# A streaming-encoder block: the input projection ahead of the second norm's row, and attention's heads in pairs

**Trace summary.** One profiled execution on the slowest core, in us unless ns is written; L12 is line 12 of the kernel. 1 busy time (PEld: TensorE's weight loads), 2 busy tenths in 40 slices (PEclk: granted clock), 3 DMA queues, 4 the chain that ended last, 5 costly groups with the idle time before them and its releaser, 6 DMA issues.

```text
span 1057.5 us, 11316 instructions
## 1 busy us (share of the span) xinstructions
PE 993.2 (94%) x4595; PEld 421.6 (40%) x4595; DVE 214.3 (20%) x479; ACT 129.3 (12%) x200; POOL 8.6 (1%) x27
## 2 busy tenths in 40 slices
PE   8999999999999999999999989899999989898996
PEld 6684534343433333333333333333334333333333
DVE  2134421112111111111212111111112121111104
ACT  2452200101010001010101000010001010010002
POOL 0001000000000000000000000000000000000000
PEclk9999999999999999999999999999999999999999
DMA  9955379999999999999999999999999999999992
GB/s 326 409 231 195 143 317 420 414 404 428 428 427 426 429 429 429 428 428 430 428 429 428 428 429 428 428 428 429 429 429 428 426 431 429 428 428 428 430 429 115
DMA packets 37826, 418.43 MB, mean 396 GB/s; under 512 B 4600, under 2 KB 5136, under 8 KB 10160
## 3 DMA queue, kind: packets, MB, share of 16 engines
q1 hardware_dynamic: 36320, 417.35, 93.8%
q10 hardware_dynamic: 1488, 0.82, 0.3%
HBM read 417.10 MB, written 1.05 MB: 395 GB/s over the span
## 4 chain that ended last, share of the span: by engine, by line
PE 59%; DMA 32%; DVE 4%; issue 2%; ACT 2%; ACTq 0%; DVEq 0%; SPq 0%
PE bank L942 58%; DMA ring<-in_w_gate_up_dram 32%; DVE area L831 1%; DVE area L828 1%; PE bank L1281 1%; DVE area L781 1%; DMA area<-in_norm_g_dram 1%; DVE area L835 1%; ACT area L526 0%; DVE sel L598 0%; PE bank L965 0%; DVE xn L920 0%; ACT area L447 0%; ACT area L445 0%; ACT area L443 0%
## 5 line engine op out<-in xcount | busy, mean ns | idle before, releaser
L942 PE MATMUL bank<-ring,area 128*64 128x512 f32 (+1 forms) x3088 | 701.2, 597 | 36.8 <-DMA ring<-in_w_gate_up_dram 30.4
L942 PEld LDWEIGHTS bank<-ring,area 128*64 128x64 f32 (+1 forms) x3088 | 220.9, 138 | 484.8 <-issue 410.5
L825 DVE TENSOR_SCALAR area<-bank 128x512 f32<-128x512 f32 x32 | 22.1, 692 | 472.9 <-PE bank L942 472.9
L524 ACT ACTIVATE area<-area 128x512 f32<-128x512 f32 x32 | 20.2, 630 | 503.9 <-DVE area L825 503.9
L942 PE MATMUL bank<-masks,xn 128*128 128x128 f32 x544 | 73.0, 288 | 1.0 <-issue 0.2
L942 PEld LDWEIGHTS bank<-masks,xn 128*128 128x128 f32 x544 | 66.7, 196 | 17.9 <-issue 14.1
L840 DVE COPY wide<-bank 64x512 f32<-64x512 f32 x32 | 22.2, 694 | 205.6 <-PE bank L942 205.6
L529 ACT ACTIVATE wide<-bank 64x512 f32<-64x512 f32 x32 | 18.9, 590 | 254.7 <-PE bank L942 254.7
L942 PE MATMUL bank<-area,ring 128*128 128x256 f32 x192 | 42.0, 380 | 0.3 <-DVE area L616 0.3
L942 PEld LDWEIGHTS bank<-area,ring 128*128 128x128 f32 x192 | 36.3, 190 | 5.4 <-DVE area L616 0.6
L942 PE MATMUL bank<-bias,sel 64*128 64x512 f32 x128 | 37.2, 641 | 0.0
(11 more groups left out here) (137 smaller groups left out, 289.4 us busy)
## 6 DMA issues: line engine op xcount, KB each, us to landing
ring<-in_w_gate_up_dram SPq DMA_DIRECT2D x112, 2048.0 KB, 31.7
ring<-in_w_down_dram SPq DMA_DIRECT2D x56, 2048.0 KB, 35.3
ring<-in_w_gate_up_dram SPq DMA_DIRECT2D x28, 1024.0 KB, 12.5
ring<-in_w_down_dram SPq DMA_DIRECT2D x14, 1024.0 KB, 11.9
ring<-in_w_in_dram SPq DMA_DIRECT2D x8, 512.0 KB, 10.1
ring<-in_w_in_dram SPq DMA_DIRECT2D x4, 1024.0 KB, 18.5
ring<-in_w_out_dram SPq DMA_DIRECT2D x4, 1024.0 KB, 16.9
area<-in_w_gate_up_dram SPq DMA_DIRECT2D x4, 1024.0 KB, 8.1
```

The source lines that it names most:

```text
L524: a.activation(sig, gatec, ACT.Sigmoid, scale=ALPHA).then_inc(sig_ok, 1)
L825: v.tensor_scalar(gatec, gbank[:], LIMIT, None, ALU.min).then_inc(gc, 1)
L942: return t.matmul(o, l, r, start=start, stop=stop, skip_group_check=True)
```

**Timings so far.**

| what | before |
|---|---|
| median of 3 runs (lowest, highest) | 1057.35 us (1056.17, 1058.25) |
| the profiled execution: its time, its span | 1059.32 us, 1057.5 us |
| TensorE matmuls busy | 993.2 us, 94% |
| VectorE, ScalarE busy | 214.3 us, 129.3 us |
| the chain that ended last | TensorE 59%, DMA 32%, VectorE 4% |
| experts' matmuls (TensorE, 128x512 form) | x3088, busy 701.2 us, of them waiting for weights 30.4 us before |
| HBM read | 417.10 MB, 395 GB/s over the span |

**Computes.**

```python
h = rms_norm(x, norm1_g)
q, k, v, u = split(h @ w_in)                    # 1024 -> 3*512 + 512
sb = stick_breaking_attention(q, k, v)          # 8 heads of 64, log space:
#   log_keep = log_sigmoid(-z) where key < query, else 0
#   after    = reverse cumulative sum of log_keep over keys - log_keep
#   a        = exp(log_sigmoid(z) + after) where key < query, else 0;  out = a @ v
sb = rms_norm per head(sb, sb_norm_g)
pool = multiscale_pool(u, w_pool, pool_scale)   # trailing means over 2, 4, 8, 16 frames
x = x + concat(sb, pool) @ w_out
h2 = rms_norm(x, norm2_g)
# top 4 of 32 experts by h2 @ w_router + b_router, softmax of the four logits as gates
x = x + sum over chosen experts of gate * (clamped SwiGLU(h2 @ w_gate_up + b) @ w_down + b)
out = rms_norm(x, final_norm_g)
```

**Patch.** The second norm's row is no longer waited for with the other gains; it is transposed in the middle of the Q and K projection, and the second half's first gain multiply is cut in two. ScalarE takes the absolute values and exponentials of two pairs of heads and then their two logarithms. In the scores and the values TensorE alternates between a pair's two heads. One of the per-head mean squares moves into the U projection, and three of the warming matmuls go.

```diff
-            keep_warm(20)
-            for i in range(4):
+            keep_warm(17)
+            for i in range(3):
                 pe.wait_ge(vecs_in[i], 16)
             pe.wait_ge(consts, 5)
-            t.transpose(bank[0][:, 0:16], vecs[:], ident[0:16, 0:16])
-            for s in range(2):
-                m = t.transpose(bank[0][:, 16 + s:24:2], g2rows[:, s::2], ident[0:4, 0:4])
-            m.then_inc(vec_t, 1)
+            t.transpose(bank[0][:, 0:16], vecs[:], ident[0:16, 0:16]).then_inc(vec_t, 1)
+            def turn_g2():
+                pe.wait_ge(vecs_in[3], 16)
+                for s in range(2):
+                    m = t.transpose(bank[4][:, s:8:2], g2rows[:, s::2], ident[0:4, 0:4])
+                m.then_inc(vec_t, 1)
...
-            pe.wait_ge(tr_c, 2)
             for k in range(KD):
+                if k < 4 and k % 2 == 0:
+                    pe.wait_ge(g1_c, 2 + k // 2)
                 if k == 4:
+                    turn_g2()
                     pe.wait_ge(tr_a, 8)
...
-            for tt in range(TT):
-                normalise(tt, tt + 1, 2 + tt)
+            normalise(0, 1, 2)
             dve.wait_ge(vec_t, 1)
-            v.tensor_copy(vecT[:], bank[0][:, 0:24]).then_inc(vec_c, 1)
+            v.tensor_copy(vecT[:, 0:16], bank[0][:, 0:16]).then_inc(vec_c, 1)
+            normalise(1, 2, 3)
             dve.wait_ge(vec_c, 1)
-            for tt in range(TT):
-                gained(2 * tt + 1, tt, 0, hT, G1)
+            def first_half(tt, k, n):
+                dve.wait_ge(tr, 2 * tt + 1)
+                v.tensor_tensor(
+                    hT[:, k:k + n, tt * P:(tt + 1) * P],
+                    bank[4 + 2 * tt][:, k * P:(k + n) * P].rearrange("p (k t) -> p k t", k=n),
+                    G1[:, k:k + n].unsqueeze(2).to_broadcast([P, n, P]), ALU.mult).then_inc(g1_c, 1)
+            first_half(0, 0, 4)
+            first_half(1, 0, 2)
+            first_half(1, 2, 2)
+            dve.wait_ge(vec_t, 2)
+            v.tensor_copy(G2, bank[4][:, 0:8]).then_inc(vec_c, 1)
...
-            softplus_tail(0)
-            softplus_tail(1)
+            softplus_exp(0)
+            softplus_exp(1)
+            softplus_log(0)
+            softplus_log(1)
...
             square_out(0)
-            softplus_tail(2)
+            softplus_exp(2)
+            softplus_exp(3)
             square_out(1)
-            softplus_tail(3)
+            softplus_log(2)
+            softplus_log(3)
...
+                zb = [bank[2 * (j % 2) + h] for h in range(2)]
+                q = [qkT[h * HD:(h + 1) * HD, j, :] for h in range(2)]
+                kk = [qkT[h * HD:(h + 1) * HD, NPAIR + j, :] for h in range(2)]
                 for h in range(2):
-                    mm(zb[:, 0:S], kk[:, 0:P], q, start=True)
-                    m = mm(zb[:, S:S + P], kk[:, P:S], q[:, P:S])
+                    mm(zb[h][:, 0:S], kk[h][:, 0:P], q[h], start=True)
+                for h in range(2):
+                    m = mm(zb[h][:, S:S + P], kk[h][:, P:S], q[h][:, P:S])
...
                 for h in range(2):
-                    mm(ob[:, 0:S], vtok[:, 0, hd:hd + HD], wt[:, 0:S], start=True)
-                    m = mm(ob[:, P:S], vtok[:, 1, hd:hd + HD], wt[:, S:S + P], stop=True)
+                    mm(ob[h][:, 0:S], vtok[:, 0, hd[h]:hd[h] + HD], aw[j % 2][:, h, 0:S], start=True)
+                for h in range(2):
+                    m = mm(ob[h][:, P:S], vtok[:, 1, hd[h]:hd[h] + HD], aw[j % 2][:, h, S:S + P],
+                           stop=True)
...
-            project_u(1)
+            project_u(1, range(0, 5))
             mean_squares(1)
+            project_u(1, range(5, KD))
```

More of the change, by code:

```diff
@@ L204, in build @@
         consts, ones_c, pool_c, iota_f, edge_c = map(sem, ("consts", "ones_c", "pool_c", "iota_f", "edge_c"))
-        vec_t, vec_c = sem("vec_t"), sem("vec_c")
+        vec_t, vec_c, g1_c = sem("vec_t"), sem("vec_c"), sem("g1_c")
         warm = sem("warm")
@@ L433, in _, with softplus_exp @@
                              scale=float(HD) ** -0.5).then_inc(q_c, 1)
-            def softplus_tail(j):
+            def softplus_exp(j):
                 t = lw[j % 2]
@@ L445, in softplus_tail, with softplus_log @@
                 a.activation(t[:], t[:], ACT.Exp, scale=-1.0).then_inc(t2, 1)
+            def softplus_log(j):
+                t = lw[j % 2]
                 act.wait_ge(t2, j + 1)
@@ L677, in pool_mix @@
                                        op0=ALU.mult, op1=ALU.subtract).then_inc(mix_ok, 1)
+            dve.wait_ge(vec_c, 2)
             dve.wait_ge(wrouter_in, 16)
@@ L987, in project_v @@
                 for k in steps:
+                    if k == 0:
+                        pe.wait_ge(vec_c, 2)
                     if k % 4 == 0:
@@ L994, in project_v, with project_u @@
                     m.then_inc(v_ok, 1)
-            def project_u(b):
-                for k in range(KD):
+            def project_u(b, steps=range(KD)):
+                for k in steps:
                     if b == 0 and k % 4 == 0:
@@ L1004, in project_u @@
                                start=(k == 0 and c % 2 == 0), stop=(k == KD - 1 and c % 2 == 1))
-                m.then_inc(u_ok, 1)
+                if k == KD - 1:
+                    m.then_inc(u_ok, 1)
             def scores(j):
@@ L1011, in scores @@
                     pe.wait_ge(a_exp, 2 * j - 2)
+                zb = [bank[2 * (j % 2) + h] for h in range(2)]
+                q = [qkT[h * HD:(h + 1) * HD, j, :] for h in range(2)]
+                kk = [qkT[h * HD:(h + 1) * HD, NPAIR + j, :] for h in range(2)]
                 for h in range(2):
-                    zb = bank[2 * (j % 2) + h]
-                    q = qkT[h * HD:(h + 1) * HD, j, :]
-                    kk = qkT[h * HD:(h + 1) * HD, NPAIR + j, :]
-                    mm(zb[:, 0:S], kk[:, 0:P], q, start=True)
-                    m = mm(zb[:, S:S + P], kk[:, P:S], q[:, P:S])
+                    mm(zb[h][:, 0:S], kk[h][:, 0:P], q[h], start=True)
+                for h in range(2):
+                    m = mm(zb[h][:, S:S + P], kk[h][:, P:S], q[h][:, P:S])
                 m.then_inc(z_ok, 1)
@@ L1034, in values @@
                     pe.wait_ge(o_c, j - 1)
+                ob = [bank[4 + j % 2][h * HD:(h + 1) * HD, :] for h in range(2)]
+                hd = [(2 * j + h) * HD for h in range(2)]
                 for h in range(2):
-                    hd = (2 * j + h) * HD
-                    ob = bank[4 + j % 2][h * HD:(h + 1) * HD, :]
-                    wt = aw[j % 2][:, h, :]
-                    mm(ob[:, 0:S], vtok[:, 0, hd:hd + HD], wt[:, 0:S], start=True)
-                    m = mm(ob[:, P:S], vtok[:, 1, hd:hd + HD], wt[:, S:S + P], stop=True)
+                    mm(ob[h][:, 0:S], vtok[:, 0, hd[h]:hd[h] + HD], aw[j % 2][:, h, 0:S], start=True)
+                for h in range(2):
+                    m = mm(ob[h][:, P:S], vtok[:, 1, hd[h]:hd[h] + HD], aw[j % 2][:, h, S:S + P],
+                           stop=True)
                 m.then_inc(o_ok, 1)
@@ L1125, in logits @@
                     if tt == 0 and k % 4 == 0:
-                        pe.wait_ge(tr_c, 3 + k // 4)
+                        pe.wait_ge(tr_c, 1 + k // 4)
                     elif k == 0:
-                        pe.wait_ge(tr_c, 5)
+                        pe.wait_ge(tr_c, 3)
                     elif k == 4:
@@ L1321, in _ @@
                 pe.wait_ge(n_acc, 4)
-                pe.wait_ge(tr_c, 9)
+                pe.wait_ge(tr_c, 7)
                 def all_tokens(i, r, first):
```

**Effect.** About level: a run takes 0.27% less time than it did.

| what | before | after |
|---|---|---|
| median | 1057.35 us (1055.69 to 1059.26, 9 runs) | 1054.5 us (1054.0 to 1055.38, 9 runs) |
| the profiled execution: its time, its span | 1059.32 us, 1057.5 us | 1054.5 us, 1052.8 us |
| TensorE matmuls busy | 993.2 us | 992.1 us |
| VectorE, ScalarE busy | 214.3 us, 129.3 us | 214.2 us, 124.2 us |
| ScalarE's instructions | 200 | 196 |

The ratio is 0.9973 (95% interval 0.9963 to 0.9982): 2.85 us faster, where 6.0 us were forecast. The two traces lie further apart than the medians, 4.7 us by their spans; the traced execution of before took 1059.32 us, longer than each of its nine timed ones.

What follows compares the result with a forecast made beforehand. TensorE's chain of waits was taken to bind from 11.87 to 68 us and from 83 us, full transfer engines from about 140 us; 2.2 + 2.0 + 1.2 + 0.6 = 6.0 us gave 1051.3 us, range 1047.5 to 1055.0.

Steps and rivals of the forecast that it cites:

- A microsecond of TensorE ahead of the experts is a microsecond of the end: Whole kernel: TensorE's gains before 140 us start the full transfer stretch earlier and come off the end nearly one for one.
- The table loads: Second half of attention: two ScalarE loads of 1.28 us go, third pair's weights come about 2.0 us earlier; 2.0 us.
- The clock: Around the 2.13 us wait in attention's second half: clock 0.83 cost 1.7 us; closing the gap returns 1.2 us.
- The opening: Kernel start: without waiting for the second norm's row, the projection starts at about 9.7 instead of 11.87 us; 2.2 us.
- A late landing of the other gains: Opening: no row shows how early the other small rows land, so its term could be 0 to 2.8 us.
- The heads by turns: Attention's scores and values: alternating heads brings 99 ns per 192 columns towards 85; 0.9 us over 64 records, 0.6 counted.
- The way to the other side: Opening and before the experts: late small rows delay the projection a microsecond, clock falls at a new gap; 1058.5 us; slower 0.04.

**Why the forecast had the right sign and less than half the size.**

**What moved the time.** The change takes 2.85 us off (1057.35 to 1054.5 us, ratio 0.9973, interval 0.9963 to 0.9982), and most of it comes from the third pair of heads. With exponentials, then logarithms, taken for two pairs at a time, two table loads of 1.28 us leave ScalarE's chain, and TensorE goes from that pair's sums to its values in 4.21 us instead of 5.97: 1.76 us. With this part alone the kernel took 1055.11 us beside 1057.75 (the unchanged kernel itself came out at 1055.78 and 1057.75 us in that session, so the 1.76 us rest on the traces). With one load put back into the changed kernel, the wait ahead of those values grew from 0.53 to 2.05 us and the time from 1054.03 to 1056.66 us. The new opening adds 1.15 us at the end of the Q and K projection, averaged over four traces with it and four without, and the heads by turns 0.25 us. That makes 3.2 us, beside 2.85 us measured first and 3.6 us (interval 2.1 to 4.8) in a second session. Of the 6.0 us forecast, most of the 1.2 us for the clock is missing, 1.05 us of the opening, 0.35 us of the heads by turns and 0.24 us of the loads.

**A microsecond of TensorE ahead of the experts is a microsecond of the end: right in the traces.** From the router's matmuls to the end, eight traces (each of the two kernels twice, and four kernels with a part of the change or an addition) took 936.1 to 937.7 us, and the difference goes with the clock in the first expert: 936.1 to 936.6 us where it is 0.91 over 140 to 160 us, 937.3 to 937.7 where it is 0.83. The transfers take nothing back.

**The table loads, forecast 2.0 us: right, 1.76 us.** Two loads are 2.56 us. Most of the other 0.80 us went because ScalarE, done earlier, waited 0.74 us for TensorE's pooled products ahead of the third pair's weights, where it had not waited before. The Trainium skill (ScalarE: Activation LUTs, section Table sets: the hidden batching unit) has the rule behind it: batch the calls by table set, not by function. The trace agrees, ScalarE's instructions falling from 200 to 196. The Trainium skill (ScalarE: Activation LUTs, section What ACT_TABLE_LOAD costs) puts a switch at 2.66 us, 1.28 for the load and 1.38 for a drain; here a load took 1.28 us, the next function began 0.01 to 0.02 us later, and a load with a function of 0.20 us delayed TensorE by 1.51 us in all. The measurement decides: 1.28 us a load.

**The clock, forecast 1.2 us: the step that was wrong in kind.** The forecast read 0.83 of the clock after the 2.13 us wait in one trace and took it for a property of the kernel. Three other traces with a wait of 2.05 to 2.13 us in the same place (the unchanged kernel again, the new opening alone, the changed kernel with one load put back) have full clock behind it; the fall cost 1.59 us and came in one of four. The trace read for the forecast came from an execution of 1059.32 us, at the long end. Over 63 further executions of the unchanged kernel the time runs from 1054.28 to 1060.06 us and goes with the mean granted clock: 35 executions at 0.995 or less have a median of 1058.06 us, 28 at 0.996 or more one of 1055.59. The changed kernel's 15 executions lie between 1053.35 and 1055.38 us, all at 0.994 to 0.996. So it lacks the slowest clocks of the unchanged kernel (18 of 63 at 0.993), but also the fastest (20 of 63 at 0.997 to 0.999). On average the two had nearly the same clock, 0.9953 and 0.9955, which over a span of 1055 us is 0.2 to 0.3 us (an estimate) in place of 1.2. At one and the same clock the changed kernel is still faster, by 3.2 us at 0.995 (medians of 9 and 5 executions) and 2.0 us at 0.996 (8 and 9). What the clock gives back by itself was not isolated: filling the wait with warming matmuls gave 0.9991 (0.9979 to 1.0004), which holds both nothing and the whole 1.6 us.

**The opening, forecast 2.2 us: mis-sized, 1.15 us.** The new start was forecast well, 9.7 us against 9.61 on average over four traces, though with a spread of 9.24 to 10.39 us, by when the warming matmuls speed up (between 3 and 6 us nine of them ran in the latest of these traces, fourteen in the earliest). Two things were missed. First, the wait of 1.74 us for the norm's row was a draw: in a second trace of the same kernel twenty warming matmuls lasted 7.30 us instead of 6.33, and TensorE went on without waiting for the row; the projection began at 11.07 instead of 11.87 us, and at 11.28 on average over the four traces with the old opening. Second, the row's transposes were not removed but moved: they now interrupt the projection, and the way from its start to V grew from 27.73 to 28.25 us, which the forecast left out. Of these 0.52 us, 0.33 are the two transposes (24.40 to 24.73 us) and some 0.1 each the matmul ahead of them and the one behind. A late landing of the other gains, named as the risk, was not what bound in the latest start: the warming matmuls ran from 1.14 to 7.93 us there, and the copy of the gains behind them held the second half's normalising to 8.40 us.

**The heads by turns, forecast 0.6 us: mis-sized, 0.25 us.** Four blocks went from 3.18 to 3.03 us for 32 records, or from 99 to 95 ns a record where the forecast's estimate was 85; the first scores went from 1.68 to 1.58 us. The estimate carried the rate of the experts' 512-column matmuls over to blocks of 256 and 128 columns.

**The way to the other side**, late small rows and a new fall of the clock ahead of the experts, did not come. A slow stretch in the first expert is in all eight traces, with the old kernel and the new. Whether it costs the changed kernel more than the old one is open: the traced executions had mean clocks of 0.994 to 0.996, and none at 0.998 or 0.999, where 11 of the unchanged kernel's 63 executions lie and none of the changed kernel's 15, was traced. A trace of the changed kernel at 0.996 has 0.91 over 20 us in that stretch; without it, it would be at some 0.998 (an estimate). So the unchanged kernel may at times have been spared it.

**What to carry to other kernels.**

Ahead of pricing a stall or a slow clock from one trace, look where that execution lies among the timed ones: a trace from the long end shows costs that the median doesn't have. When a wait at the start goes, ask what stands next in line (here the warming matmuls and a copy), and count the work that is moved, not only the wait that ends. Table loads on a chain that TensorE waits for are worth up to their 1.28 us each, until the chain waits for something else: the two taken away, 2.56 us, gave 1.76, and one put back cost 1.51 with its function of 0.20. Those hidden behind a projection are worth nothing: the two taken from the first two pairs only lengthened ScalarE's wait for the V projection, from 2.69 to 5.31 us.

**What the runs showed that was not expected.**

- The unchanged kernel against itself: 1055.78 us over 12 executions, 1057.75 over 35, ratio 0.9986 (0.9973 to 0.9999). Differences under 2 us need traces beside times here.
- The clock's spread goes with the length of the wait ahead of the third pair's values. The kernels with the short wait of 0.53 us (the changed one and the one with the pairs alone) ran at 0.994 to 0.996 in all of 27 executions. Those with a wait of 2.05 to 2.13 us (the unchanged one, the opening alone, one load put back) ran at 0.993 to 0.999 over 86, 25 of them at 0.997 or more. Why is not shown.
- The warming matmuls at the start: seventeen took 5.13 to 6.79 us in four executions of the new opening, twenty 5.93 to 7.30 us in four of the old. The Trainium skill (TensorE: Matmul & The Clock Gate, section Part 1: The HAM clock gate) says that the gate's window runs on its own and isn't reset by a kernel's start, so that the slow matmuls at a start vary from run to run; these durations agree.
- In the first expert TensorE slows down in all eight traces: its second matmul takes 8.64 to 9.56 us for 32 records, where the first takes 7.09. Ahead of it TensorE runs matmuls of 32 rows, then four transposes and small products with short waits. What a kernel without this stretch takes was not tried.
